# Encoder trunk on one core: a reordered convolution mixer, and one half sum per round moved from DMA to VectorE

### Which function is being tuned?

```python
def short_conv_mixer(xn, w_in, conv_w, w_out):
    """y = W_out( B * conv3( C * h ) ), centred depthwise width-3 convolution."""
    b_gate, c_gate, h = jnp.split(xn @ w_in, 3, axis=-1)
    u = c_gate * h
    conv = lax.conv_general_dilated(u, conv_w[:, None, :], window_strides=(1,), padding=[(1, 1)], ...)
    return (b_gate * conv) @ w_out

def sq_relu_mlp(xn, w_up, w_down):
    return jnp.square(jax.nn.relu(xn @ w_up)) @ w_down
```

### Which lines change?

1. The second half of the sum for P5 is made by VectorE, in all three stages; GpSimd's DMA makes three of the eight halves, and the one for P7 waits for VectorE's P5 sum.
2. In the mixer, `copy_b` of the rounds 1 and 3 stands ahead of the split of its slot on ScalarE, not behind both; `y_hi` follows at P4 (P5 in round 2) instead of D6 (D1); on VectorE `times_b` stands ahead of the split at D4 and P4 (D0 and P5 in round 2), `y_lo` ahead of the one at D5 (D1).
3. In the mixer and MLP 1, the first round's block B22 is loaded after the first two tiles of the plain products.
4. In the MLPs, the low part of one turned block of round 0 stands between the two half splits at P1, not behind both.

```diff
-SUMS_DVE = [("P5", 0), ("P7", 0), ("P6", 0), ("P4", 0)]
+SUMS_DVE = [("P5", 0), ("P5", 1), ("P7", 0), ("P6", 0), ("P4", 0)]
...
-                load_block(1, "B22", at + 6 if st == 0 else None)
+                if st == 0:
+                    load_block(1, "B22", at + 6)
                 load_down(1, 0)
                 load_down(1, 1)
+                if st:
+                    load_block(1, "B22", None)
...
                         if name == "P7":
-                            pool.wait_ge(added["P5"], 16 * (nth(st, r) + 1))
+                            pool.wait_ge(sums.sem, sums.at("P51", nth(st, r)))
...
-                            if r % 2 and name == "D6":
-                                y_hi(r - 1)
-                            if r == 2 and name == "D1":
-                                y_hi(1)
+                            if r % 2 and name in ("P3", "D4"):
+                                copy_b(r - 1, int(name == "D4"))
...
                             split(slot + 2)
+                            if name == ("P5" if r == 2 else "P4"):
+                                y_hi(r - 1)
...
-                            if r % 2 and name in ("P3", "D4"):
-                                copy_b(r - 1, int(name == "D4"))
...
                             slot = slot_of(st, r, name)
+                            if name in (("D0", "P5") if r == 2 else ("D4", "P4")):
+                                times_b(r - 1, int(name[0] == "P"))
+                            if name == ("D1" if r == 2 else "D5"):
+                                y_lo(r - 1)
...
-                            if r == 2 and name in ("D0", "P5"):
-                                times_b(1, int(name == "P5"))
-                            if r == 2 and name == "P7":
-                                y_lo(1)
...
-                            if r % 2 and name in ("D4", "D5"):
-                                times_b(r - 1, int(name == "D5"))
-                            if r % 2 and name == "D6":
-                                y_lo(r - 1)
...
-                        split(slot + 2)
                         if name == "P1" and r == 1:
+                            split(slot + 2, (0,))
                             hidden_lo(0, "C12")
+                            split(slot + 2, (1,))
+                        else:
+                            split(slot + 2)
```

More of the change, by code:

```diff
@@ L865, in stage @@
                 for r in range(1, STAGE_ROUNDS[st]):
-                    for name in ("P5", "P7", "P6", "P4"):
+                    for name in ("P7", "P6", "P4"):
                         if (name, 1) in SUMS_DVE:
@@ L872, in stage @@
                         if name == "P7":
-                            pool.wait_ge(added["P5"], 16 * (nth(st, r) + 1))
+                            pool.wait_ge(sums.sem, sums.at("P51", nth(st, r)))
                         else:
-                            last = {"P5": "P1", "P6": "P5", "P4": "P6"}[name]
+                            last = {"P6": "P5", "P4": "P6"}[name]
                             pool.wait_ge(lo_ready, 2 * (slot_of(st, r, last) + 1) + 2)
```

### What does the profiler show before the change?

The page is one execution under the profiler, slowest core; times in us unless marked ns, Lnnn a source line. Parts: engine busy times, 40 slices in busy tenths (PEclk is TensorE's granted clock), DMA queues, the critical chain, the costliest instruction groups (busy, mean ns, idle before and its releaser), DMA issues.

```text
span 2325.3 us, 28870 instructions
## 1 busy us (share of the span) xinstructions
PE 2249.2 (97%) x10267; PEld 1845.5 (79%) x10267; DVE 1800.2 (77%) x1935; ACT 1346.8 (58%) x1740; POOL 303.2 (13%) x432
## 2 busy tenths in 40 slices
PE   8999999999999999999999888989999999999998
PEld 6888888878778788878788666878787887887887
DVE  5777888857888888888866867866688788788885
ACT  5555555437666566656656544555665665665564
POOL 4445555500000000000000000000000000000000
PEclk9999999999999999999999999999999999999999
DMA  9555555556888887987765866847687898797855
GB/s 257 163 162 151 156 145 167 158 174 225 244 230 268 237 251 245 260 238 235 199 215 206 250 177 195 253 119 234 204 259 211 250 271 217 245 280 212 244 174 181
DMA packets 328576, 497.72 MB, mean 214 GB/s; under 512 B 14185, under 2 KB 145554, under 8 KB 319634
## 3 DMA queue, kind: packets, MB, share of 16 engines
q1 hardware_dynamic: 318050, 423.88, 55.5%
q0 software_dynamic: 9792, 71.31, 16.7%
q10 hardware_dynamic: 624, 1.07, 0.1%
HBM read 422.79 MB, written 2.10 MB: 183 GB/s over the span
## 4 chain that ended last, share of the span: by engine, by line
PE 85%; DMA 6%; DVE 5%; ACT 2%; issue 2%; POOLq 0%; ACTq 0%; POOL 0%; DVEq 0%
PE pair L471 19%; PE pair L475 19%; PE pair L473 19%; PE m L1134 8%; PE m L1139 7%; PE m L1137 7%; DMA raw<-raw 5%; DVE w_lo L567 3%; ACT w_hi L563 2%; PE m L976 1%; PE m L1192 1%; PE m L1040 1%; PE m L908 1%; DVE beside L1976 0%; DVE raw L1920 0%
## 5 line engine op out<-in xcount | busy, mean ns | idle before, releaser
L563 ACT ACTIVATE w_hi<-raw 128x1024 fp32r<-128x1024 f32 x796 | 814.8, 1055 | 676.4 <-DVE raw L1920 288.8
L567 DVE TENSOR_TENSOR w_lo<-raw,w_hi 128x1024 fp32r<-128x1024 f32 x796 | 941.6, 1221 | 331.8 <-ACT w_hi L563 327.4
L471 PE MATMUL pair<-w_hi,yT_hi 128*128 128x512 f32 x1264 | 502.3, 397 | 9.5 <-DVE yT_lo L1990 7.2
L475 PE MATMUL pair<-w_hi,yT_lo 128*128 128x512 f32 x1264 | 494.0, 391 | 0.0
L473 PE MATMUL pair<-w_lo,yT_hi 128*128 128x512 f32 x1264 | 493.5, 390 | 0.0
L450 DVE TENSOR_TENSOR w_lo<-raw,w_hi 128x1024 fp32r<-128x1024 f32 x208 | 256.1, 1253 | 136.3 <-ACT w_hi L439 134.9
L439 ACT ACTIVATE w_hi<-raw 128x1024 fp32r<-128x1024 f32 x208 | 217.9, 1058 | 244.2 <-PE pair L475 243.3
L471 PE MATMUL pair<-w_hi,xT_hi 128*128 128x512 f32 x832 | 334.5, 402 | 4.0 <-DVE w_lo L450 3.2
L475 PE MATMUL pair<-w_hi,xT_lo 128*128 128x512 f32 x832 | 327.3, 393 | 0.0
L473 PE MATMUL pair<-w_lo,xT_hi 128*128 128x512 f32 x832 | 327.1, 393 | 0.0
L471 PEld LDWEIGHTS pair<-w_hi,yT_hi 128*128 128x128 f32 x1264 | 238.3, 189 | 62.4 <-DVE yT_lo L1990 7.6
(11 more groups left out here) (184 smaller groups left out, 2326.9 us busy)
## 6 DMA issues: line engine op xcount, KB each, us to landing
raw<-in_mlp_w_up SPq DMA_DIRECT2D x128, 1024.0 KB, 7.2
raw<-in_mlp_w_down SPq DMA_DIRECT2D x256, 512.0 KB, 7.0
raw<-raw POOLq DMA_DIRECT2D x68, 1024.0 KB, 8.7
raw<-in_ab_w_in SPq DMA_DIRECT2D x256, 256.0 KB, 4.0
raw<-in_conv_w_in SPq DMA_DIRECT2D x32, 1024.0 KB, 6.2
raw<-in_ab_w_out SPq DMA_DIRECT2D x64, 256.0 KB, 4.5
raw<-in_conv_w_in SPq DMA_DIRECT2D x32, 512.0 KB, 7.6
raw<-in_conv_w_out SPq DMA_DIRECT2D x32, 512.0 KB, 6.0
```

The costliest lines, as they stand in the source:

```text
L471: nc.tensor.matmul(dst[:, tt], at(hi, kt, tt), w_hi[:, ring, q], start=begin, stop=False)
L475: mm = nc.tensor.matmul(dst[:, tt], at(lo, kt, tt), w_hi[:, ring, q], start=False, stop=end)
L563: nc.scalar.activation(w_hi[:, entry % HALVES], src, ACT.Copy).then_inc(hi_ready, 1)
L567: nc.vector.tensor_tensor(w_lo[:, entry % HALVES], src, w_hi[:, entry % HALVES].bitcast(F32), ALU.subtract).then_inc(lo_ready, 1)
```

### How long did it take before?

| what | before |
|---|---|
| median of 3 runs | 2329.94 us (2326.16 to 2333.78) |
| the profiled execution, its span | 2327.06 us, 2325.3 us |
| TensorE matmul busy | 2249.2 us (97%) |
| VectorE busy, ScalarE busy | 1800.2 us (77%), 1346.8 us (58%) |
| VectorE busy, 600 to 1000 us (MLP 0) / 1300 to 1600 us (mixer) | 83 to 84% / 71 to 80% |
| TensorE busy, 600 to 1000 us / 1300 to 1600 us | 98 to 100% / 85 to 92% |
| granted TensorE clock, same stretches | 1.00 / 0.95 to 0.97 |
| adding DMA, 1 MB, 68 of them | median 8.7 us from issue to landing |
| VectorE sums of half a block (L1920), 68 of them | 2284 ns each |
| matmul of 512 columns (L471, L473, L475) | mean 390 to 402 ns; they overlap, one starts each 0.23 us |

### What was expected?

The prediction took TensorE, busy for 97% of the span, to set the time. Gains of 24 + 7 + 11 + 1 = 43 us, less 3 us for new waits, took 2330 to 2290 us, range 2276 to 2310.

### What happened to the run time?

The kernel now needs 2.5% less time.

The changed kernel takes 2272.32 us (median of 4 runs, 2272.19 to 2272.94); the kernel before, run beside it, took 2329.44 us. The ratio is 0.9754, with a 95% interval of 0.9737 to 0.9771: 57 us faster.

The account below looks back on a forecast made before the run.

Parts of the forecast that it names:

- TensorE sets the time, and its idle time is what can be won: Whole kernel: TensorE is busy for 97% of the span, and the change can win its idle time.
- The waits in the mixer, 24 us of 28.3: Mixer: TensorE's waits for copies of b, products with b and y's low part mostly vanish; 24 us won.
- the last round's part: Mixer, last round: part of the 12.0 us of waits for products with b stays, its order being unchanged.
- Matmuls at the lower clock behind stalls, 7 us: Mixer: some six matmuls behind each stall take 0.63 us instead of 0.39; six stalls fewer give some 7 us.
- P5's second half on VectorE, 11 us: All stages: 15 waits of 15.7 us for a low part look like this half's adding DMA; 11 us taken back.
- about 2 us to spare: VectorE: the 2.28 us sum sits ahead of the split of P5's first half, which has about 2 us to spare.
- the forecast's rival: P5's first half: VectorE's added 2.28 us makes TensorE wait 2.3 us in 17 rounds, 39 us; about 2338 us; slower 0.03.
- The other two items, "1 or 2 us": Order of the loads and place of the turned block: worth 1 or 2 us, entered in the sum as 1.
- Less 3 us for new small waits: Kernel's sum of gains: 3 us taken off for new small waits.

### Why was the prediction right in its direction and too small?

The forecast was 2290 us, 40 us off the kernel before; the change took 57 us off. The main cause of the measured outcome is the new order of steps in the convolution mixer. On the kernel before it alone brings 2327.1 to 2290.5 us, 36.6 us; with it alone taken out of the changed kernel, that takes 36.8 us longer. It works as the forecast said: copies of b, products with b and halves of y stood behind weight splits in engines that run their lists in order, and TensorE stood still until they came, 9.1, 12.0 and 7.2 us, 28.3 us in all. The step that failed most is the price of the order of the loads, put at 1 or 2 us together with the place of the turned block: the order of the loads alone is worth 9.1 us. Next comes the loss at the lower clock, put at 7 us and measured at 11.0.

- **TensorE sets the time, and its idle time is what can be won.** Right: of the 54.1 us by which the span fell, 41.8 us are idle time of TensorE and 12.3 us shorter matmuls, though VectorE got 33 us more to do.
- **The waits in the mixer, 24 us of 28.3.** The size was near: with the mixer's order alone changed, TensorE's idle time fell by 26.1 us. One reading was wrong. The forecast let the last round's part of the waits for products with b stay, since its order is the same, and by its count (25 us of 28.3) took it for about 3 us. In the trace of the kernel before that part is one wait of 0.30 us, and it is gone. The 2.8 us that the changed kernel still waits for products with b are three waits of 0.71, 1.43 and 0.70 us in rounds 1, 2 and 3, whose order did change.
- **Matmuls at the lower clock behind stalls, 7 us.** The mechanism was right, the size was not: the same matmuls took 11.0 us less with the mixer's order alone (2249.2 to 2238.2 us), and the granted clock from 1300 to 1600 us went from 0.95 to 0.97 up to 1.00. The forecast counted 1.2 us for each of six stalls, from six matmuls of 0.63 us instead of 0.39. Six times that difference is 1.4 us; by their starts, 0.43 us apart instead of 0.23, it is 1.2 us. Either way it left out the turn that comes ahead of them: of the five turns that stood still for over 3 us in the mixer, four took 1.09 to 1.12 us and one 0.76 us, where a turn without a stall takes 0.60 us.
- **P5's second half on VectorE, 11 us.** The cause was right in the MLPs, the size too large: with the sum back on the DMA the changed kernel took 6.2 us longer. In the MLPs the kernel before waited 12.7 us for this half, in 11 of their 14 rounds, and the changed kernel does not wait for it. The other four of the 15 waits for a low part, 3.0 us, stood in the mixer; two of them, 0.60 and 0.77 us, are still there in the changed kernel (0.59 and 0.76 us), so the DMA did not make those. The step that failed is that a sum of 2.28 us finds room ahead of P5's first half, which was said to have "about 2 us to spare", and costs nothing there. The room was not quite enough. The chain of waits of the changed kernel shows it in one round of the first MLP, 4.40 us of two sums, a low part, and then the matmul:

```profile
674.17 4.40 DVE raw L1921 x2
678.57 1.15 DVE w_lo L567
679.72 0.14 issue
679.85 0.47 PE m L1137
```

  TensorE stood idle for 0.34 us there, so the room was about 1.9 us (2.28 less 0.34, an estimate). It waits at this place in every round of the MLPs, 0.33 to 0.60 us, 5.2 us in all. This is the forecast's rival, by which TensorE would wait 2.3 us in each of 17 rounds, at a fraction of its size.
- **The other two items, "1 or 2 us".** This step failed most: the order of the loads alone is worth 9.1 us (2281.45 us with it put back). The forecast did not look at the entries of the stages, where the waits stood in the trace of the kernel before:

```profile
PE m L1192 <- issue: 5.7, 1, 5.7
...
PE m L1212 <- ACT beside L1507: 2.8, 1, 2.8
```

  The first is a turn in the last MLP, the second a turn of u in the mixer. In the run with the loads put back the queue of loads stands for 13.3 and 12.8 us at block B22's load, the tiles of the plain products land late behind it, and TensorE waits 4.8 and 2.7 us. The stalls cost more than themselves, since the clock fell behind them: matmuls took 3.2 us more than in the changed kernel, and the granted clock was 0.97 from 1600 to 1700 us, where the changed kernel has 1.00.
- **Less 3 us for new small waits.** The new waits are those at P5's first half: 5.2 us in the MLPs and one of 0.81 us in the mixer. Together with the 11 us the forecast had 8 us net for this sum, against 6.2 us measured; that the net came near is partly luck, since the waits that went and the new ones were both larger than it had them.

The terms as measured are 36.8, 6.2 and 9.1 us, together 52.1 us of the 57.1. The place of the turned block was not run by itself (its wait in the first MLP went from 1.7 to 0.8 us). The kernel before had medians of 2327.1 to 2329.4 us in three sets, so 2 us of what is left may be its spread; the rest, about 3 us, stays open.

In-order engines are the root of the main cause. The Trainium skill, "TensorE: Matmul & The Clock Gate", section "Architectural detail: the array is 16× 32×32, not 1× 128×128", calls ScalarE and VectorE strict FIFO. The traces agree: in the kernel before, TensorE had ended its work on the input of the copy of b by 1329.95 us, and the copy started only at 1333.80 us, after ScalarE's split, which had waited 3.49 us for VectorE. With the copy placed ahead the split waits the same 3.49 us and TensorE not at all.

Behind the six stalls in the mixer of the kernel before, the matmuls of 512 columns start 0.42 to 0.43 us apart for 2.2 to 3.5 us, then 0.23 us. The same page of the Trainium skill, section "Wait — 56ns, not 53.3ns?", gives 426.7 ns from start to start for 512 columns at 1.2 GHz; the trace agrees.

### What carries over to other kernels?

Where one engine sets the time, go through every wait of it, also the ones at the entries of stages and the ones labelled "issue", and ask for each which step ends it and what stands ahead of that step in its engine's list or queue; a step that other engines need goes ahead of a split or load that waits for someone else. A stall costs more than its length: here the lower clock behind stalls was 11 us beside 26 us of idle time. Undoing each part by itself and adding the main part alone to the old kernel shows whether the parts add up: the mixer's order gained 36.6 us alone on the old kernel, and taking it out of the new one cost 36.8 us.

### What was not expected?

- The lower clock took most of the turns themselves (1.09 to 1.12 us where 0.60 us is usual), not only the matmuls behind them. But with only the copies of b put back, a stall of 4.56 us left a turn at 0.63 us while one of 4.57 us in the same run gave 1.09 us; behind both, the matmuls then started 0.42 to 0.43 us apart. So the loss behind a stall can't be worked out from its length alone.
- The kernel before spread over 13 us in one set (2320.45 to 2333.37, 7 runs) and the changed kernel with P5's sum on the DMA over 7 us (2276.02 to 2283.21, 4 runs); the changed kernel over 0.75 us (2272.19 to 2272.94, 4 runs). The adding DMA took 7.0 to 12.0 us to land in the kernel before. It is not shown that this spread is what spreads the time: the other kernels here with the sum on VectorE spread over 1.3 to 4.2 us, but the one with the mixer's order alone, with the sum on the DMA, over no more than 2.9 us.
